# First loads of three stages moved into the stage ahead, last stores awaited in the stage behind

### What does this kernel compute?

```python
h = RMSNorm(x); z = h @ W_in          # columns for head groups A, B, C
# A: dilated window attention, 6 heads; the sample reads cache_a (8 x 1024 rows) and its new rows
# B: gated linear recurrence (HGRN2), 4 heads; ends with a state s_p
# C: sparse attention, 6 query and 2 kv heads, three branches:
#    compressed blocks, selected blocks, window of 512; the sample reads pages of cache_c by page_table
x = x + concat(A, B, C) @ W_o
x = x + HierMoE(RMSNorm(x))           # 16 experts, two for each token
```

### What was edited?

Three classes beside `prompt_early` hold the first tiles and semaphores of a stage and are made one stage earlier: `dense_early` (for `sample_a`, in the room of `p_w`), `sparse_early` (for `sample_c`) and `mix_early` (for `mix_and_experts`). Their loads are issued by SP in the stage ahead. Waits for a stage's last stores are taken out of its end and stand in the next stage. The result of `sample_c`'s last sequence is stored by SP and ACT, three transfers each, and no longer by POOL.

```diff
+class dense_early(Early):
+    def load_first(self, sp, t):
+        sp.dma_start(self.ident, t["ident"][:, :]).then_inc(self.const_in, 16)
+        sp.dma_start(self.q, t["zr"][SEQ:N_TOK, Z_AQ:Z_AQ + 384]).then_inc(self.const_in, 16)
+        self.load_kv(sp, t, 0, 0)
+        self.load_new(sp, t, 0, 0, self.new0)
+        self.load_kv(sp, t, 0, 1)
+        self.load_new(sp, t, 0, 1, self.new0)
+        self.load_kv(sp, t, 1, 0)
+        self.load_kv(sp, t, 1, 1)
...
@@ project
-        w = sb("w", [P, KD, D_IN])
+        w = dense.room[:, :].rearrange("p (k n) -> p k n", n=D_IN)
...
                     stores(i)
+                for c in ("AQ", "AK", "AV"):
+                    waits(sp, seen, (z_out[c].sem, z_out[c].at(1)))
+                waits(sp, seen, (pe_z.sem, pe_z.at(TILES - 1, len(CH))))
+                dense.load_first(sp, t)
                 store_b(TILES - 1)
...
-                sp.wait_ge(s_stored, 16 * 6)
-                ob_out.wait(sp, TILES)
+                sp.wait_ge(s_stored, 16 * 2)
...
@@ prompt_attention
+                waits(sp, seen, (prompt.pc_stored, 16))
                 sp.dma_start(kc[:, :], t["pc"][:, 0:P]).then_inc(pc_in, 16)
...
+                    if job == 2 and 3 <= n < PT - 1:
+                        mix.load_wo(sp, t, 2 * (n - 3))
+                        if n < 5:
+                            mix.load_constants(sp, t, n - 3)
+                    if job == 3 and n == PT - 3:
+                        for s in range(2):
+                            waits(sp, seen, (o_out[s], 16 * (len(jobs) // 2)))
+                        mix.load_tile(sp, t, slice(0, P), P)
+                        mix.load_x(sp, t, slice(0, P), P)
                     waits(sp, seen, (done, x + 1))
...
-                for s in range(2):
-                    sp.wait_ge(o_out[s], 16 * (len(passes) // 2))
...
@@ sample_a
-                load(1, 0, k_in)
-                load(0, 1, v_in)
-                load(1, 1, v_in)
+                for half in range(2):
+                    dense.load_new(sp, t, 1, half, new[1])
...
-                        load(i + 2, 1, v_in)
+                        load(i + 2, 1)
+                        if i + 3 == PAIRS:
+                            sparse.load_first(sp, t)
+                            waits(sp, seen, (dense.b_stored.sem, dense.b_stored.at(TILES)), (dense.s_stored, 16 * HB))
                     waits(sp, seen, (dve_s.sem, dve_s.at(i, 5)))
...
-                for b in range(2):
-                    o_out[b].wait(sp, PAIRS // 2)
...
@@ sample_c
+        def store_last(eng, g):
+            for r in range(RC):
+                eng.dma_start(t["oc"][SEQ + LAST * DEC_S:SEQ + (LAST + 1) * DEC_S, :, g * RC + r, :],
+                              o[LAST % 2][32 * g + 8 * r:32 * g + 8 * r + 8, :, :]).then_inc(last_out, 16)
...
+                waits(sp, seen, (dve_s.sem, dve_s.at(LAST, dve_s.per)))
+                store_last(sp, 0)
+                waits(sp, seen, *((c.sem, c.at(DEC_B // 4)) for c in early.sa_stored))
                 sp.wait_ge(q_ev, 10)
-                sp.dma_start(t["pc"][:, :], kcr[:, :]).then_inc(pr_out, 16)
-                sp.wait_ge(pr_out, 16)
+                sp.dma_start(t["pc"][:, :], kcr[:, :]).then_inc(prompt.pc_stored, 16)
...
@@ mix_and_experts
-                sp.dma_start(wo[:, :, :], t["w_o"][0].rearrange("(k p) n -> p k n", p=P)).then_inc(const_in, 16)
...
+                waits(sp, seen, *((s, 16 * (4 * PT // 2)) for s in mix.pa_stored))
...
-                pe.wait_ge(const_in, 16 * 14)
+                pe.wait_ge(const_in, 16 * 17)
```

284 lines of the change are left out of this document (171 added, 113 removed).

### What does the profiler show before the change?

How to read it: one execution, slowest core, us unless ns; L and a number is a source line. 1 busy time by engine, 2 the same in 40 slices (tenths; PEclk the granted TensorE clock), 3 DMA queues, 4 the chain that set the end, 5 groups by cost and what they waited for, 6 DMA issues and landing times. The chain is left out here.

```text
span 1997.5 us, 32494 instructions
## 1 busy us (share of the span) xinstructions
PE 1670.5 (84%) x11834; PEld 983.4 (49%) x11835; DVE 850.6 (43%) x2372; ACT 497.3 (25%) x1134; POOL 196.7 (10%) x284
## 2 busy tenths in 40 slices
PE   6999999999948579997988888489962998999980
PEld 3555555555535367774556565345531443444430
DVE  1455565565532213433775655233341333333334
ACT  1212222212212113333766565201100111111110
POOL 0011111011100001211000000000004000000004
PEclk9999999999968769996999999789975999999995
DMA  9110010110059364443633322423361578762227
GB/s 313 58 47 31 22 38 27 34 38 27 24 192 321 60 173 110 127 130 106 213 122 111 111 94 86 145 83 100 109 211 32 183 262 301 273 210 84 84 84 268
DMA packets 144954, 251.97 MB, mean 126 GB/s; under 512 B 31660, under 2 KB 112620, under 8 KB 144300
## 3 DMA queue, kind: packets, MB, share of 16 engines
q1 hardware_dynamic: 129980, 177.32, 28.2%
q0 software_dynamic: 10240, 56.15, 8.3%
q10 hardware_dynamic: 4608, 16.78, 2.1%
HBM read 205.34 MB, written 74.23 MB: 140 GB/s over the span
## 5 line engine op out<-in xcount | busy, mean ns | idle before, releaser
L340 PE MATMUL p_acc<-p_w,p_hT 128*128 128x384 f32 (+2 forms) x1152 | 424.4, 522 | 12.1 <-DMA b_s<-in_state_b 5.3
L340 PEld LDWEIGHTS p_acc<-p_w,p_hT 128*128 128x128 f32 x1152 | 216.8, 191 | 193.8 <-issue 104.9
L2323 PE MATMUL m_hid<-m_w,m_xT 128*128 x512 | 231.9, 606 | 12.6 <-DMA m_w<-in_moe_w 9.5
L2323 PEld LDWEIGHTS m_hid<-m_w,m_xT 128*128 128x128 f32 x512 | 96.0, 192 | 129.7 <-issue 129.7
L2704 DVE COPY m_xT<-m_tp 128x512 f32<-128x512 f32 x32 | 22.1, 692 | 291.4 <-PE m_tp L2315 291.4
L2267 PE MATMUL m_acc<-m_wo,m_catT 128*128 128x512 f32 (+1 forms) x288 | 134.7, 623 | 9.7 <-DVE m_st L2559 5.9
L1182 ACT ACTIVATE pa_p<-pa_p,pa_nb 128x64 f32<-128x64 f32 (+8 forms) x192 | 123.5, 644 | 38.3 <-DVE pa_nb L1217 37.1
L2340 PE MATMUL m_acc<-m_w,m_hT 128*128 x256 | 115.3, 593 | 1.4 <-ACT m_hT L2426 1.4
L1098 PE MATMUL pa_tp<-pa_ident,pa_p 128*128 128x128 f32 (+1 forms) x660 | 105.3, 289 | 10.8 <-ACT pa_pT L1171 7.2
L1171 ACT ACTIVATE pa_pT<-pa_tp 128x512 f32<-128x512 f32 (+2 forms) x144 | 74.3, 537 | 85.2 <-PE pa_tp L1098 85.0
L1098 PEld LDWEIGHTS pa_tp<-pa_ident,pa_p 128*128 128x128 f32 (+1 forms) x660 | 69.7, 141 | 50.1 <-issue 20.7
(11 more groups left out here) (383 smaller groups left out, 2344.8 us busy)
## 6 DMA issues: line engine op xcount, KB each, us to landing
m_w<-in_moe_w SPq DMA_DIRECT2D x48, 1024.0 KB, 9.8
sa_kv<-in_cache_a SPq DMA_DIRECT2D x16, 1536.0 KB
out_a_s<-in_cache_a POOLq DMA_DIRECT2D x8, 3048.0 KB, 12.5
sc_x<-in_cache_c SPq DMA_DIRECT2D x64, 256.0 KB, 4.2
tmp_ys<-m_cat ACTq DMA_DIRECT2D x16, 512.0 KB, 3.6
tmp_ys<-m_x ACTq DMA_DIRECT2D x16, 512.0 KB, 3.7
p_w<-in_w_in SPq DMA_DIRECT2D x3, 2048.0 KB, 10.4
p_w<-in_w_in SPq DMA_DIRECT2D x4, 1536.0 KB
```

The source lines that it names most:

```text
L340: last = pe.matmul(bank(i, c)[:, 0:cw], hT[i % 2][:, k, :], w[:, k, c0:c0 + cw], start=k == 0, stop=k == KD - 1)
L2323: last = pe.matmul(hid[s][:, :], xT[:, k, :], w13[:, bass.ds(e % WB * KD + k, 1), :].rearrange("p o n -> p (o n)"), start=k == 0, stop=k = ...
```

### How long did it take before?

| what | value |
|---|---|
| median of three runs | 2002.16 us |
| the profiled execution | 2000.47 us |
| its span on the core | 1997.5 us |
| TensorE matmul busy | 1670.5 us (84%) |
| VectorE, ScalarE, GpSimd busy | 850.6, 497.3, 196.7 us |
| mean DMA rate | 126 GB/s, 251.97 MB in all |
| granted TensorE clock, mean | 0.92 of full speed |

### What was expected?

TensorE was taken to set the pace inside stages and to idle at their boundaries, behind stores, barrier and loads. 18.8 + 6.9 + 25.5 - 1.0 = 50.2 us off 2000.47 gave 1950.3, forecast as 1951, range 1939 to 1966.

### Did it help?

Run time went down by 2.2%.

The changed kernel takes 1958.74 us (median of four runs, 1956.25 to 1961.06). The ratio to the kernel before is 0.9783, with a 95% interval of 0.9766 to 0.9800: faster, by 43.4 us of medians. The profiled execution takes 1956.25 us and its span is 1953.7, 43.8 less than before. The forecast was 1951, with a range of 1939 to 1966. The time lies in the range and beyond the forecast's own bounds of 1945 to 1957 by 1.7 us. Of the 50.2 us of the forecast's sum 43.8 came. That the time lies in the range does not say that each term was right; the experiments tell which were.

A forecast was written before the change was run, and what follows sets the result against it.

The forecast's parts named there:

- Experts' stage: At the last stage's start, TensorE begins 25.5 us earlier because its loads are issued in `prompt_attention`, at a cost of 1.0.
- Barrier and start of `sample_c`: After `sample_a`, SP's last store at 685.0, barrier 686.4, TensorE at 686.6 against 705.44: 18.8 us earlier.
- Keys of `sample_a` at 588.5: Start of `sample_a`: SP held by early transfers until 583.5, so TensorE reaches the keys 4.0 us later than before.
- Rival B: SP's queue takes the eight transfers without being held and `sample_a` begins 17 us earlier: 1934, chance 0.08.
- Recovered in the first pair's values: Inside `sample_a`, the first values run with quiet DMA engines: 5.4 us credited of 6.4, bounds 0 and 6.4.
- Price of the loads for `sample_c`: Beside pairs 3 and 4 of `sample_a`, these loads cost 3 us, bounds 0 to 12.8, being smaller and less dense.
- SP behind these loads: End of `sample_a`: SP through at 676 to 682, last queued store wanted at 683.7; no delay, up to 4 us if later.
- Start of `prompt_attention`: After `sample_c`, SP and ACT issue the last stores with no landing awaited: TensorE starts 6.9 us earlier, at 908.3.
- Rival A: Transfers cost more: SP held longer in `project`, no gap recovered, two more gaps; 1972 full price, 1961 half; chance 0.17.
- C: W_o and the constants hold SP in `prompt_attention`, a pass waits for queries or store: 13.7 for 1, 1964; chance 0.06.
- D: Experts' stage still waits for a late constant load or first tile; the 25.5 us are lost: 1976, chance 0.04.
- E: Slower than before: TensorE stalls wherever transfers run beside it; 1960 at 0.11 us each, 2010 at 0.75; chance 0.03.

The follow-up runs named there:

- e4: Changed kernel with the experts' loads (W_o, constants, first tile) asked for behind the last barrier again; 1984.17 us, ratio 0.9923.
- e3: Changed kernel with only the first pair's keys and values asked for in `project`, the second pair's behind the barrier; 1943.32 us, ratio 0.9729.
- e1: Changed kernel with VectorE awaiting the mask of `sample_a` before its first softmax instead of at the head of its stream; 1958.43 us, ratio 0.9797.
- e6: Changed kernel with SP waiting at the end of `sample_c` until the last six stores and the compressed keys have landed; 1958.74 us.
- e2: Changed kernel with all keys, values and queries of `sample_a` asked for behind the barrier again, mask behind the first keys; 1952.51 us, ratio 0.9771.
- e5: Changed kernel with the loads of `sample_c` (page table, weights, constants, first pages) asked for behind the barrier again; 1977.31 us, ratio 0.9891.
- e7: Changed kernel with GpSimd issuing all of the last six stores of `sample_c`, as before, and nothing awaited; 1970.30 us.
- e11: e9 with the transfers of `sample_a` reordered and the loads of `sample_c` divided, so that few lie beside TensorE's values; 1937.98 us, ratio 0.9702.
- e9: Changed kernel with three edits: mask awaited later, only the first pair asked for in `project`, pair 2's stores ahead of `sample_c`'s loads; 1942.04 us, ratio 0.9707.
- e8: Changed kernel with pair 2's four stores ahead of the early loads of `sample_c` on SP instead of behind them; 1959.69 us.

### Why was the prediction right, and where its sum was off?

- **Experts' stage** (25.5 forecast): 25.08 in the gap, 24.1 when undone in e4. Right, by the steps given. Their cost in the prompt, 1.0: between 0 and 2.5, right.
- **Barrier and start of `sample_c`**: 2.9 us from the last result to TensorE's first work by the forecast, 3.08 measured. Right; the 8.0 us missing from the 18.8 were lost ahead of it.
- **Keys of `sample_a` at 588.5**: 588.54. Right, and e3 shows that the reason was: SP's queue held by eight transfers ahead of five stores. Rival B's gain was there to be had by order alone.
- **The step that was missed**: "TensorE does the queries' transposes and is at the keys" left out that VectorE waits for the mask at the head of its stream. All of the stage's data was moved ahead but the mask. It cost 4.84 us in the profiled execution, 1.9 of waiting and the rest of clock; e1 gives 3.8 of it back. In e6, where the clock rose all the same, it cost 2.1.
- **Recovered in the first pair's values**, 5.4 of 6.4 credited: 6.0 to 6.5 (e2, e5). Right. What the forecast called "caused by nothing shown" is a wait for instructions (last section).
- **Price of the loads for `sample_c`**, 3 taken from bounds of 0 and 12.8: 6.6 to 7.2 (e2, e5). Mis-sized by some 4 us. The reason given, that these transfers are smaller and less dense, is refuted: with the weights the DMA share read 1.36 at 156 GB/s, higher than the 1.06 of the big transfers at 369 GB/s (changed kernel):

```profile
657.00:666.00 9.00, 6.67 (x166) 5.67 (x166) 2.59 (x5) 2.54 (x5) 0.00 (x0) 0.94 1.36 156
```

  Density should have been read as share and not as rate.
- **SP behind these loads**: at 687 instead of 676 to 682, which delayed VectorE's last result by 1.6 us in the profiled execution. The forecast had named the delay (up to 4 us) and taken it at nothing; it is there in two of eight traces.
- **Start of `prompt_attention`**, 6.9: 5.27. The direction is right and the cause is not. The 6.4 us behind GpSimd's last issue were put down to the landing; by the trace they are 1.4 of landing, 4.0 of GpSimd's DRAIN and 1.0 of barrier and start, and by e6 and e7 1.3 of what was saved is the landing and 4.1 what follows from GpSimd's issue, the DRAIN above all. And the store price of 0.33 was that of another store: these take 0.8 to 0.9.
- **A bound**: for a queue held until all has landed the forecast has its keys 10 us later. By its own steps it is 8.3 (553.8 + 34 + 2.8 + 1.4 + 0.8 = 592.8, against 584.47), so that A's full price is 1.7 too high.

Of the 6.4 us between 50.2 and 43.8, the mask explains 4.84, the loads' price about 4, the stores at the boundary 1.6; `sample_c` adds 1.0; what the first values recovered beyond the credit (0.6 to 1.1), the loads' cost in the prompt (about 1) and the experts' stage (3.4) go the other way. The last is scatter: in the eleven kernels of the experiments that stage took 693.6 to 699.3. So it is in part luck that the time came within 8 us of the forecast: misses of 11.4 us stand against 5.0 to 5.5 the other way, most of these scatter. Rival A (1961 at half price) was the nearest in kind: its two further gaps are there, its longer hold of SP and its lost recovery are not. C and D were not seen. E as a whole (slower than before) was not seen, but its price of 0.11 us for each us of transfers was exceeded beside the loads of `sample_c` (some 7 us for their 31). Its 1960 at that price lies near the time too, and the time alone could not have told A and E apart.

### What carries over to other kernels?

When loads are moved ahead of a barrier, list everything that the next stage's engines await at the head of their streams, and leave nothing behind it; one load of 0.5 MB kept there cost 4.8 us in the profiled execution, nearly as much as the first values had gained. Put only as much into an in-order queue ahead of the stage's last stores as it can issue before these are ready: half of the transfers gave 11 us more than all of them by the ratios (0.9729 and 0.9783), 15 by the medians. Mind what each engine still does between its last transfer and the barrier: here GpSimd's DRAIN of some 4 us was paid only where GpSimd had the stage's last result to issue.

### What did the runs show of the hardware?

**Gaps of TensorE called issue stand at fixed instructions and end behind an instruction packet.** In the changed kernel the first values break ahead of their last matmul (0.53 us), the second behind 153 of 216 (3.47; 55 and 8 follow), the third behind 91 (1.48), and the scores of pair 4 behind two (1.30). From one to the next lie 1 + 36 + 54 + 9 + 153 = 253 matmuls (the rest of the values, scores, key and weight transposes, values again), 63 + 36 + 54 + 9 + 91 = 253, and 125 + 2 = 127; with a weight load each that is 506, 506 and 254 instructions. Where e11 has gaps in the second values and in pair 4's scores, they stand behind the same matmuls. The page shows that instructions come through the same DMA engines:

```profile
q8 instruction: 84, 1.38, 0.3%
```

that is 16.4 KB for each packet. The trace also holds the times of these packets. In the changed kernel:

| gap in | TensorE stops | packet of q8 | TensorE goes on |
|---|---|---|---|
| first values | 620.99 | 619.16 to 620.12 | 621.52 |
| second values | 639.97 | 640.82 to 641.85 | 643.44 |
| third values | 663.44 | 661.78 to 663.25 | 664.91 |
| fourth scores | 669.80 | 668.15 to 669.67 | 671.10 |

All 55 gaps that the timelines put down to issue in the values and scores of `sample_a`, in 13 traces, end 1.2 to 1.7 us behind the end of such a packet. So they are waits for instructions. Transfers delay the packet: in the first values it began 2.0 to 2.7 us into the run where the DMA share was 0.01 to 0.08 (nine kernels), 3.2 and 4.1 us where it was 0.73 (e9 and e11), 4.9 and 5.2 us where it was 1.06 (before and e2).

The gaps follow. Where the share was 1.06 or more through a run of values (the first of before and e2, the third of all kernels but before and e5), the gaps of the run and of the scores behind it add up to 2.8 to 5.3 us. Where it was 0.01 to 0.08 they are 0.5 to 1.2 (first values of nine kernels); the third values of before and e5, at 0.02, have none, and a pause of 0.8 to 1.1 us in the scores behind them. Between these lie shares of 0.36 to 0.73 with gaps of 1.8 to 3.5 us, and one of 0.23 with 0.79 (second values of e11).

The Trainium skill, Runtime: NRT & Kernel Launch, section Instruction fetch mechanics, gives blocks of 16 KiB, 256 instructions, fetched through the engine's own DMA queue, and holds the fetch to be mostly hidden. The blocks agree with these distances (two, two and one, less the instructions that are no matmul or load) and with the 16.4 KB; that it is hidden does not, where transfers meet a run of small matmuls. The two terms of the forecast that would not exist by that rule, 5.4 and 3.0, were 6.0 to 6.5 and 6.6 to 7.2. No run takes the fetch itself away.

**A gap is often paid twice.** Behind a long gap the granted clock falls: scores of 36 matmuls took 5.67 us at a clock of 1.0, and 6.3 to 8.6 us behind gaps of 2.2 to 3.7 us, as the earlier trace rows already had in one case. Behind gaps of 1.8 us or less in the first values they took 5.67 (1.81 in e9 is the longest).

**Scatter of `sample_c` comes with the clock.** `sample_c` in three executions, from its first work to the prompt's, with no edit in it. In the changed kernel:

```profile
694.66:900.09 205.43, 188.52 (x3597) 149.29 (x3597) 66.65 (x318) 57.42 (x122) 30.77 (x55) 0.92 0.43 116
```

in e2:

```profile
690.96:892.08 201.12, 184.46 (x3597) 147.46 (x3597) 66.66 (x318) 57.32 (x122) 30.78 (x55) 0.95 0.43 119
```

and in e9:

```profile
675.62:886.09 210.47, 193.23 (x3596) 152.07 (x3597) 66.55 (x318) 57.43 (x122) 30.80 (x55) 0.89 0.41 114
```

Work of VectorE and ScalarE is the same to 0.1 us, TensorE's granted clock is 0.92, 0.95 and 0.89, and the length goes with it. What sets the clock there stays open. The scatter of the experts' stage does not go with it: 690.8 us at a clock of 0.91 and 699.3 at 0.90, but 693.6 at 0.91 (e8) and 694.2 at 0.90 (before) too.
